# Attention in steps of two batches: scores of two, fillers of two, values of two

## The edit

TensorE's loop over the batches goes by two: the scores of the next two batches, then the fillers of both, then the values of both. On VectorE the rope of the units that end in a batch's step comes ahead of the difference of the batch before, not behind it. ScalarE's, GpSimd's and the queue's programs, the number of buffers and every wait are as they were.

```diff
     scores(slots[0].b)
     scores(slots[1].b)
-    for n, slot in enumerate(slots):
+    for n in range(0, len(slots), 2):
         if n + 2 < len(slots):
             scores(slots[n + 2].b)
-        for u, half in slot.pieces:
+            scores(slots[n + 3].b)
+        for u, half in slots[n].pieces + slots[n + 1].pieces:
             unit(u, half)
-        values(slot.b)
+        values(slots[n].b)
+        values(slots[n + 1].b)
     mix(0)
...
         b = slot.b
         if b.last:
             mask(b)
+        for u in slot.done("proj"):
+            rope(u)
         if diff is not None:
             difference(diff)
             norm.append((n + 2, diff))
         diff = b if b.last else None
-        for u in slot.done("proj"):
-            rope(u)
         while norm and norm[0][0] <= n:
             normed(norm.pop(0)[1])
```

## The program it belongs to

```python
s = jnp.einsum('bhcqd,bhckd->bhcqk', qb, kb).astype(jnp.float32) * scale
...
s = jnp.where(mask, s, neg)
p = jax.nn.softmax(s, axis=-1)
a = p[:, :, 0] - lam * p[:, :, 1]
outs.append(jnp.einsum('bhqk,bhkv->bhqv', a.astype(v.dtype), v[:, :, :kend]))
```

## Baseline

| | |
|---|---|
| median of 3 runs | 1981.22 us (1979.8 to 1985.01) |
| profiled execution, its own time | 1987.33 us |
| its span, the slowest core | 1986.3 us |
| TensorE matmuls busy | 1698.7 us, 86% of the span |
| VectorE, ScalarE, GpSimd busy | 924.9, 876.0, 451.6 us |
| exponentials | 576, 599.0 us busy, 1066 ns each |
| score matmuls | 4352, 229.0 us busy |
| value matmuls | 4352, 352.7 us busy |
| 700 to 820 us (attention) | TensorE busy 116.86 of 120 us, granted clock 1.00 |
| 1300 to 1420 us (end of the attention) | TensorE busy 102.95 of 120 us, granted clock 0.96 |

### Profiler output for the unedited kernel

How to read it: one execution, slowest core, us unless ns; L and a number is a source line. 1 busy time by engine, 2 the same in 40 slices (tenths; PEclk the granted TensorE clock), 3 DMA queues, 4 the chain that set the end, 5 groups by cost and what they waited for, 6 DMA issues and landing times.

```text
span 1986.3 us, 42628 instructions; the slowest of 8 cores (1967.7 to 1986.3 us)
## 1 busy us (share of the span) xinstructions
PE 1698.7 (86%) x15488; PEld 1030.5 (52%) x15488; DVE 924.9 (47%) x2445; ACT 876.0 (44%) x1047; POOL 451.6 (23%) x960
## 2 busy tenths in 40 slices
PE   3388864539999999999999999988869999899897
PEld 1255543215676667666676666655424444344343
DVE  2375322204546555564655556444342553464344
ACT  0021342611676767666676666667432131130220
POOL 3022221403334333343433333321000000000000
PEclk9789977769999999999999999999989999999998
DMA  9955444631534243143414202073234544553551
GB/s 169 185 155 145 127 124 116 96 74 25 55 50 76 31 76 59 33 76 59 78 31 76 39 10 39 18 115 84 88 106 152 170 160 169 142 202 132 157 180 64
DMA packets 161275, 195.74 MB, mean 99 GB/s; under 512 B 124080, under 2 KB 137904, under 8 KB 150192
## 3 DMA queue, kind: packets, MB, share of 16 engines
q1 hardware_dynamic: 137536, 130.39, 24.8%
q0 software_dynamic: 23536, 62.63, 17.0%
HBM read 189.54 MB, written 45.09 MB: 118 GB/s over the span
## 4 chain that ended last, share of the span: by engine, by line
PE 74%; DVE 8%; DMA 6%; issue 5%; ACT 3%; SPq 2%; POOL 1%; DVEq 0%; ACTq 0%; POOLq 0%
PE P L727 15%; PE P L770 12%; PE P L829 12%; PE P L855 10%; PE P L751 8%; PE P L731 6%; PE P L647 3%; PE P L695 2%; PE P L792 2%; PE P L664 2%; ACT cm L905 2%; PE P L844 1%; SPq L359 1%; DVE Wm L1064 1%; DMA xo_bf<-xoT 1%
## 5 line engine op out<-in xcount | busy, mean ns | idle before, releaser
L943 ACT ACTIVATE PT<-P,cst 128x1024 bf16<-128x1024 f32 (+1 forms) x576 | 599.0, 1066 | 150.5 <-PE P L751 145.4
L770 PE MATMUL P<-VX,PT 128*128 128x129 bf16 x4352 | 352.7, 222 | 26.1 <-DVE PT L1176 24.8
L770 PEld LDWEIGHTS P<-VX,PT 128*128 128x128 bf16 x4352 | 293.0, 99 | 92.4 <-issue 38.2
L751 PE MATMUL P<-KQ 64*128 64x128 bf16 x4352 | 229.0, 220 | 14.5 <-ACT PT L943 7.4
L1166 DVE CAST VX<-P 128x128 bf16<-128x128 f32 x256 | 74.6, 292 | 285.3 <-PE P L727 285.1
L727 PE MATMUL P<-wqkv,xo_bf 128*128 128x384 bf16 x1024 | 206.6, 329 | 0.0
L547 POOL TENSOR_TENSOR kq<-ra,rb 128x64 bf16<-128x64 f32 (+1 forms) x256 | 104.1, 407 | 427.1 <-DVE rb L1170 426.7
L751 PEld LDWEIGHTS P<-KQ 64*128 64x128 bf16 x4352 | 129.9, 94 | 80.3 <-issue 22.0
L829 PE MATMUL P<-h1T,W 128*128 128x512 bf16 x608 | 139.2, 392 | 30.7 <-DMA h1T<-h1b 30.7
L994 ACT ACTIVATE hr<-P,cst 128x512 f32<-128x512 f32 x128 | 86.4, 685 | 156.2 <-PE P L829 154.7
L727 PE MATMUL P<-wqkv,xn_bf 128*128 128x256 bf16 x1024 | 153.1, 277 | 0.0
(11 more groups left out here) (117 smaller groups left out, 2021.1 us busy)
## 6 DMA issues: line engine op xcount, KB each, us to landing
W<-wfb SPq DMA_DIRECT2D x39, 1024.0 KB, 4.8
Wb<-wfb SPq DMA_DIRECT2D x25, 1024.0 KB, 4.9
wfb<-w_ff POOLq DMA_DIRECT2D x16, 1024.0 KB, 8.8
wd<-Wm SPq DMA_DIRECT2D x8, 1280.0 KB, 5.2
Wm<-wd SPq DMA_DIRECT2D x8, 1280.0 KB, 7.0
xo<-xown POOLq DMA_DIRECT2D x16, 512.0 KB, 4.1
y<-h POOLq DMA_DIRECT2D x16, 512.0 KB, 2.9
wqkv<-w_qkv POOLq DMA_DIRECT2D x8, 768.0 KB, 8.2
```

Source lines behind the costliest of these rows:

```text
L751: mm = pe.matmul(P8[:, 2 * b.buf + c, i * 128:(i + 1) * 128], KQ[64 * c:64 * c + 64, key_block(sl), :], KQ[64 * c:64 * c + 64, 3 * b.j + 1 ...
L770: mm = pe.matmul(P8[:, 4 + b.jj % 2, c * 129:(c + 1) * 129], pt[:, c, i * 128:(i + 1) * 128], k.VX[b.h % 2][:, sl, 0:129], start=(b.first ...
L943: ac.activation(out=k.PT[b.n % 3][:, :, 0:n], in_=P8[:, 2 * b.buf:2 * b.buf + 2, 0:n], func=AF.Exp, bias=cst[:, 0:1], scale=0.125).then_in ...
```

## Forecast, written ahead of the run

The prediction took TensorE to set the pace in the attention. Waits of 111, 12 and 15 us, less about 10 us of mask waits and at most 13 us of switches, made +115 us: 2096 us, range 2060 to 2130 us.

## On the chip

New time over old: 1.0642, so slower.

The changed kernel is slower: its time is 1.0642 times that of the kernel before, 95% interval 1.0586 to 1.0698, about 2110 us. In two of its four runs one die or both ran at a lower granted clock; the ratio rests on the other two, 2111.1 and 2112.2 us. The profiled execution took 2111.1 us, its slowest core 2110.1 us, 123.8 us more than before. All of that lies in the attention: from the first scores to the last values it lasted 914.3 us (505.1 to 1419.4 us), and now lasts 1038.5 us (506.1 to 1544.6 us).

The account below looks back on a forecast made before the run.

Parts of the forecast that it names:

- The wait of one pair: TensorE's second scores in each pair wait 0.47 us for an exponential: a 1.38 us chain against 0.91 us of work.
- the work beside it: On TensorE, one group of values and one of scores run beside the exponential's chain: 0.57 + 0.34 = 0.91 us.
- Its sum: Waits for exponentials in the attention: 111 us in heads with projection fillers, 12 us in the last head, 15 us for sigmoids.
- the last head: In the attention's last head ScalarE already nearly sets the pace; the change adds 12 us there.
- the 15 us for sigmoids: On ScalarE, a sigmoid of 0.69 us ahead of an exponential adds 15 us over some 64 gate units.
- The step that failed in sign: the mask: TensorE's waits for the mask in the attention, 23.2 us, were to halve, saving about 10 us.
- The step that was too small: the switches: On TensorE, half of the switches between scores and values were to go, saving at most 13 us.
- The ropes: On VectorE, the reordered ropes only keep VectorE from blocking TensorE; no size was given.
- The other side: With a short handover, values and scores cover the exponential on TensorE: about 1960 us; chance of faster 0.03.

## Afterwards

### Why the prediction was right, and which terms were mis-sized

**The main cause.** The kernel got 6.4% slower because the pair order makes an exponential wait for values that stand behind two batches' fillers (the projection and gate matmuls between scores and values). An exponential on ScalarE writes one of three PT buffers and the values read it, so the exponential of batch n+3 needs the values of n to be done, and the second scores of the next pair need that exponential. Between them TensorE has only one group of values and one of scores. The waits of the scores for exponentials rose from 7.4 to 136.4 us. With a fourth PT buffer and nothing else changed they fell to 41.8 us, and the kernel took 1.0138 times as long as the kernel before instead of 1.0642 times. With TensorE's pair order alone, VectorE's order left as it was, it took 1.0615.

**The wait of one pair.** The prediction set a start of 0.17 us, an exponential of 1.11 us and a signal back of 0.1 us (an estimate that it drew from no row), 1.38 us together, against 0.91 us of values and scores beside them: a wait of 0.47 us in a pair. Measured were 136.4 us in 243 waits, 0.56 us each. The chain itself was sized well. In one pair of the changed kernel the values of the first batch end at 706.69 us and the second scores start at 708.04 us: 1.35 us, with a start of 0.09 us, an exponential of 1.12 us and a handover of 0.14 us. The step that was mis-sized is the work beside it: the first scores end at 707.49 us, so it is 0.80 us and not 0.91 us. The prediction had added two times from start to start, and each of them holds a switch between scores and other matmuls of about 0.1 us; only one of these switches lies in that stretch.

**Its sum.** The prediction added 111 us for the heads with projection fillers, 12 us for the last and 15 us for sigmoids, 138 us; measured were 129.0 us more. Split where the scores of the last head begin, that is 112.6 us in the first seven heads and 16.4 us in the last. So the first seven heads came out at the 111 us by themselves, with fewer waits (208 in 252 pairs) that were longer; the 15 us for sigmoids, a size that the prediction did not work out from rows, don't show as a term of their own, and the last head was put a little low. With the fourth PT buffer 41.8 us stay, 34.4 us more than before. They are not the buffers' doing, as no exponential there waited for values: about three quarters of them follow a sigmoid that stands ahead of an exponential in ScalarE's program. In one stretch ScalarE sat idle for 0.88 us for the gate unit of that sigmoid while the scores of the exponential behind it were done. No run tested this alone.

**The step that failed in sign: the mask.** The prediction took off 10 us, as only half of the mask waits would stay. They grew from 24.8 to 36.5 us. The values of the second batch now follow those of the first at once, and the mask of the second stands on VectorE behind the rope of a unit that ended just before. With VectorE's old order put back in the changed kernel they were 28.1 us, still not fewer than before; so 8.4 us of them go with the rope's place, and the rest is not traced to a cause.

**The step that was too small: the switches.** The prediction allowed at most 13 us for fewer changes between score and value matmuls, since two groups took 0.91 us and their columns 0.86 us. That gave each score matmul the time of its 128 columns. But where eight scores took 0.34 us from their start to the next group's, sixteen took 0.57 us in the kernel with the fourth buffer: 0.029 us for each further one, half of the 0.058 us of a value matmul (eight took 0.57 us, sixteen 1.03 us). The switches cost more than it seemed: sixteen values and sixteen scores took 1.60 us in one go there, and 2 x 0.91 = 1.82 us in two goes, 0.22 us less for a pair, or some 60 us if all 288 pairs ran so.

What was saved is less. The new waits of the changed kernel come to 140.7 us and its span grew by 123.8 us, so some 17 us were saved. With the fourth buffer the new waits are 34.4 + 22.9 = 57.3 us and the span of 2009.3 us is 23.0 us longer than before, a saving of about 34 us. A wait that cuts a run of scores in two costs more than is counted: the trace counts it from the modelled end of a score matmul, 0.22 us after its start (219 ns on average), and in a run without a wait the next score would have started after 0.03 us. By that estimate of 0.19 us for each wait, 243 waits give back 46 us in the changed kernel and 88 waits 17 us in that with the fourth buffer, which leaves 14 and 43 us of the 60 us, near the 17 and 34 us. The Trainium skill says in "TensorEngine Tiling (Array Packing)", section Key Properties, that changing the tiling mode drains TensorE; a saving where 64-row scores and 128-row values alternate less often agrees with that, though no run here separates a drain from other costs of a switch.

**How much was luck.** The mechanism was right and it makes up the main term. That the total came so close, 115 us against 123.8 us, is in part luck: the waits for exponentials were put 9 us too high, the mask missed by 22 us the other way, and the switches saved about 4 us more than was allowed.

**The ropes.** The prediction held that their place only keeps VectorE from blocking TensorE. By itself, in the old order of TensorE, it made the kernel 1.0075 times as long (1.0057 to 1.0094), so it isn't free; half of that is mask waits (24.8 to 31.8 us), the rest is open. Within the pair order its cost doesn't show (1.0615 with the old place, 1.0642 with the new one, intervals that overlap).

**The other side.** The prediction named one way to a faster kernel: values and scores cover the exponential. They did not: around 704 to 708 us the gap of 0.55 to 0.59 us came back at each turn. The Trainium skill, "Perfetto Trace Analysis", section Optimization Strategy, says that the same gap repeated on the engine that should be saturated can mean too few buffers in SBUF or PSUM. Here it did: one more SBUF buffer of 2 KB in each partition took most of the loss away.

### What to carry to other kernels

When work is regrouped into larger steps, count the buffers again: follow each one from its reader to its next writer in the new order, and add up what the other engine has to do in between. Filler work helps only where it stands after the release that the slow engine waits for. Merging like matmuls may pay (about 34 us net of broken runs were saved here with four buffers), but not before the ring of buffers is deep enough for the step, and here the remaining waits still ate the gain. Look at the order of the other engines' own queues too: in these traces a sigmoid ahead of an exponential, or a rope ahead of a mask, held TensorE.

### What the runs showed that was not expected

A score matmul of 64 rows and 128 columns takes half the time of a value matmul of 128 rows and 129 columns, though it has as many columns. Over the runs of eight scores without a wait in the kernel before, the starts lie 0.028 us apart on every core, where those of values lie 0.060 us apart. The scores use the two halves of the rows by turns of four, so the rate is what two of them running at the same time would give, and the time of their columns is no floor. The Trainium skill, "TensorEngine Tiling (Array Packing)", section Key Properties, says that different tiles can execute matmuls in parallel, which agrees.

VectorE, busy for less than half of the span, still held TensorE: the values waited 24.8 us before and 47.7 us with four buffers for a mask of 0.42 us, because masks, ropes and differences stand in one queue. In the kernel where only the scores go in pairs, and fillers and values batch by batch, the chain of waits shows one such case:

```profile
1005.93 0.36 DVE Aj L1190
1006.39 0.31 DVE junk L1193 x2
...
1006.86 0.19 POOL rs L554
...
1007.48 0.57 POOL rs L555
...
1008.54 0.68 DVE PT L1178
1009.22 0.14 issue
1009.35 0.39 PE P L770 x4
```

The mask (L1178) waited there behind a step of VectorE that itself waited for GpSimd (L554, L555).
